# The spread cumulated decay as two products of split operands, in new work orders

## The diff under test

The log decay g is split on VectorE into a float32r part (g_hi) and the rest (g_lo). GpSimd builds a triangle from each, eight per tile, in float32r buffers; TensorE forms the cumulated decay as two float32r products with a float32r square of ones, added up in one bank. The square of ones is copied once at the start. The five lists of steps are newly ordered. Of the orders the core around the changed steps, GpSimd's list whole:

```diff
 PE_WORK
-part:3:2 sB:0 part:3:3 sA:1 part:4:0 part:4:1 sB:1 part:4:2 part:4:3 part:5:0 dcol part:5:1 part:5:2 D:1 part:5:3 D:0
-part:6:0 part:6:1 part:6:2 part:6:3 btok:0 part:7:0 pT:0 part:7:1 D:2 pT:1 part:7:2 G:2 part:7:3 part:8:0 G:1 btok:1
+part:3:2 part:3:3 sA:1 part:4:0 sB:1 part:4:1 part:4:2 part:4:3 part:5:0 dcol part:5:1 part:5:2 D:1 part:5:3 D:0
+part:6:0 part:6:1 btok:0 part:6:2 part:6:3 pT:0 part:7:0 part:7:1 pT:1 D:2 part:7:2 part:7:3 G:2 G:1 part:8:0 btok:1
 ACT_WORK
-hi:1:0 rstd hi:1:1 bkv hi:2:0 hi:3:0 hi:3:1 hi:4:0 hi:4:1 gx tap:2 hi:5:0 hi:5:1 hi:6:0 hi:6:1 tap:3 ex:0 ex:1 hi:7:0
+hi:1:0 bkv rstd hi:1:1 hi:2:0 hi:3:0 hi:3:1 hi:4:0 hi:4:1 gx tap:2 hi:5:0 hi:5:1 tap:3 hi:6:0 ex:0 hi:6:1 hi:7:0 eD:1
 DVE_WORK
-sBv:0 lo:5:1 out:4 sBv:1 mx:0 lo:6:0 conv:3:1 ndc lo:6:1 out:5 conv:3:0 pr:0 lmx:0 lo:7:0 lmx:1 out:6 lo:7:1 conv:0:0
+conv:2:1 sBv:0 out:4 sBv:1 mx:0 conv:3:1 lo:6:0 conv:3:0 ndc lo:6:1 out:5 lmx:0 pr:0 lo:7:0 lo:7:1 lmx:1 out:6 lo:8:0
 POOL_WORK
-pad:2 pad:3 ug:1 ug:0 pad:0 last:3 last:2 pad:1 ug:2 pad:4 last:0 pad:5 last:1 last:4 last:5 sl:0 sl:1 store:r2 sl:2
-sl:3 sl:4 sl:5 sl:6 sl:7 store:g1 store:btok store:lc store:r1 store:g2
+pad:2 ug:1 ug:0 pad:3 pad:0 pad:1 ug:2 last:3 last:2 last:0 last:1 last:4 pad:4 pad:5 last:5 sl:0 sl:1 sl:2 sl:3 sl:4
+sl:5 sl:6 sl:7 store:r2 store:g1 store:btok store:lc store:r1 store:g2
```

```diff
@@ -269,6 +268,7 @@
         ea = sb("ea", [P, H])
         dtb = sb("dtb", [P, H])
         spare = sb("spare", [P, 6])
+        ones_r = sb("ones_r", [P, P], F32R)
         rs = sb("rs", [P, 3])
         wt = sb("wt", [P, KD, QB])
 
@@ -312,7 +312,8 @@
 
 
 
-        B = []
+        g_hi, g_lo = sb("g_hi", [P, 3, H], F32R), sb("g_lo", [P, 3, H], F32R)
+        B, ug_hi, ug_lo = [], [], []
         for t in range(2):
             made = dict(vb0=vb0, kt0=kt0)
             if t == 1:
@@ -320,10 +321,21 @@
                     whi3 = third.enter_context(nc.sbuf_tensor("whi_third", [P, SLOT], F32R))
                 with ExitStack() as third:
                     prob = third.enter_context(nc.sbuf_tensor("prob", [P, 2, 576], F32))
+            with ExitStack() as split:
+                for n in "vb kt".split():
+                    if f"{n}{t}" not in made:
+                        split.enter_context(nc.sbuf_tensor(f"skip_{n}{t}", [P, H, P], F32))
+                for n in "aT Vt".split():
+                    split.enter_context(nc.sbuf_tensor(f"skip_{n}{t}", [P, H, P], F32))
+                ug_lo.append(split.enter_context(nc.sbuf_tensor(f"ug_lo{t}", [P, H, P], F32R))[:, :, :])
+                ug_hi.append(split.enter_context(nc.sbuf_tensor(f"ug_hi{t}", [P, H, P], F32R))[:, :, :])
             B.append({n: (made[f"{n}{t}"] if f"{n}{t}" in made else sb(f"{n}{t}", [P, H, P]))[:, :, :]
                       for n in "vb kt aT Vt U Us Vn".split()})
         B.append({n: sb(f"{n}2", [P, H, P])[:, :, :] for n in ("vb", "kt", "Vn")})
-        B[2].update({n: sb(f"{n}2", [P, H, DEC])[:, :, :] for n in ("U", "lm", "aT", "Ysb")}, Us=B[0]["Us"],
+        with ExitStack() as split:
+            ug_lo.append(split.enter_context(nc.sbuf_tensor("ug_lo2", [P, H, DEC], F32R))[:, :, :])
+        ug_hi.append(square(ug_hi[0], 0, DEC))
+        B[2].update({n: sb(f"{n}2", [P, H, DEC])[:, :, :] for n in ("aT", "U", "lm", "Ysb")}, Us=B[0]["Us"],
                     Vt=square(B[2]["Vn"], H * DEC, DEC))
         B[1].update(lm=sb("lm1", [P, H, P])[:, :, :], Ysb=sb("Ysb1", [P, H, DEC])[:, :, :])
         early = tmp[:, 0:4, :]
@@ -667,17 +679,16 @@
                                                    up[:, slot:slot + 2, end - PAD:end]), "last_kept" if s else None)
                     elif kind == "ug":
                         L = TILES[t][2]
-                        ug = B[t]["Us"]
                         pool.wait_ge(*S("gates_done", 1))
                         me.do(pool.memset(B[t]["Vt"][0:L, :, 0:L], 0.0))
                         if t == 2:
                             wait_filled(pool, ("D", 0))
-                            ug = square(ug, 0, DEC)
                         else:
                             me.do(pool.memset(joined(B[t]["Vn"]), 0.0))
                         for h in range(H):
-                            me.do(pool.tensor_scalar(ug[0:L, h, 0:L], C("utri", L, L), gt[0:L, G, t, h:h + 1], None,
-                                                     ALU.mult), "spread" if h == H - 1 else None)
+                            for n, (dst, src) in enumerate(((ug_hi[t], g_hi), (ug_lo[t], g_lo))):
+                                me.do(pool.tensor_scalar(dst[0:L, h, 0:L], C("utri", L, L), src[0:L, t, h:h + 1].bitcast(F32),
+                                                         None, ALU.mult), "spread" if n and h == H - 1 else None)
                     elif kind == "sl":
                         k = SPLIT_ORDER[t]
                         pool.wait_ge(*S("o_hi_done", t + 1))
@@ -934,7 +945,7 @@
                     if kind in PER_TILE:
                         c0, p0, L = TILES[t]
                         vb, kt, aT, Vt, U, Us, Vn, Ysb, lm = map(B[t].get, BUFFERS)
-                        ug, vn = Us if t < 2 else square(Us, 0, DEC), vn_of[t]
+                        vn = vn_of[t]
                         Wt, Wn = both(Vn, L)
                         Y32 = square(Ysb, 0, QB)
                         q = lambda h: qkv[:, h, p0:p0 + L]
@@ -961,8 +972,9 @@
                         fill(mm, step)
                     elif kind == "D":
                         pe.wait_ge(*S("spread", RANK["ug", t]))
-                        fill(pe.matmul(bank[:, 0:H * L].rearrange("p (h l) -> p h l", h=H), C("ones", L),
-                                       ug[0:L, :, 0:L], start=True, stop=True), step)
+                        to = bank[:, 0:H * L].rearrange("p (h l) -> p h l", h=H)
+                        pe.matmul(to, ones_r[0:L, :], ug_hi[t][0:L, :, 0:L], start=True, stop=False)
+                        fill(pe.matmul(to, ones_r[0:L, :], ug_lo[t][0:L, :, 0:L], start=False, stop=True), step)
                     elif kind == "G":
                         pe.wait_ge(*S("silu_done", keys_ready))
                         heads(step, L, L, k, k)
@@ -1706,6 +1718,8 @@
                 dve.wait_ge(x_in, count)
 
             V.memset(pT0[:, :], 0.0).then_inc(zeros_made, 1)
+            dve.wait_ge(ident_loaded, 16)
+            V.tensor_copy(ones_r[:, :], C("ones"))
             dve.wait_ge(par_turned, 1)
             V.tensor_copy(par_all[:, 0, 0:KD], psum[:, 7, 0:KD]).then_inc(par_turned, 1)
             dve.wait_ge(par_turned, 2)
@@ -1816,8 +1830,9 @@
                     elif kind == "g2":
                         dve.wait_ge(*S("gates_act", 1))
                         me.do(V.tensor_tensor(gt[:, AX:AX + 2], gt[:, AX:AX + 2], gt[:, RX:RX + 2], ALU.add))
-                        me.do(V.scalar_tensor_tensor(gt[:, G], gt[:, AX + 1], -1.0, per_tile(ea), ALU.mult, ALU.mult),
-                              "gates_done")
+                        me.do(V.scalar_tensor_tensor(gt[:, G], gt[:, AX + 1], -1.0, per_tile(ea), ALU.mult, ALU.mult))
+                        me.do(V.tensor_scalar(g_hi[:, :, :], gt[:, G], 1.0, None, ALU.mult))
+                        me.do(V.tensor_tensor(g_lo[:, :, :], gt[:, G], g_hi[:, :, :].bitcast(F32), ALU.subtract), "gates_done")
                     elif kind == "ndc":
                         key = ("dcol",)
                         wait_filled(dve, key)
```

More of the change, by code:

```diff
@@ L94 @@
 PE_WORK = work("""
-part:0:0 bkc part:0:1 stat part:0:2 part:0:3 part:1:0 part:1:1 part:1:2 part:1:3 tail sA:0 part:3:0 part:3:1 ba
-part:3:2 sB:0 part:3:3 sA:1 part:4:0 part:4:1 sB:1 part:4:2 part:4:3 part:5:0 dcol part:5:1 part:5:2 D:1 part:5:3 D:0
-part:6:0 part:6:1 part:6:2 part:6:3 btok:0 part:7:0 pT:0 part:7:1 D:2 pT:1 part:7:2 G:2 part:7:3 part:8:0 G:1 btok:1
-G:0 part:8:1 part:8:2 part:8:3 part:9:0 part:9:1 btok:2 part:9:2 oB:0 part:9:3 Y:2:2 Y:0:2 Z:0:2 Y:1:2 sB:2 Z:2:2 sB:3
-part:10:0 sA:2 sA:3 Y:2:4 part:10:1 Z:1:2 Y:0:4 kt:0 part:10:2 Y:1:4 Z:0:4 part:10:3 Z:2:4 part:11:0 part:11:1 pT:2
@@ L100 @@
[L100 to L104, removed]
@@ L105 @@
-proj:1:1 on:2 proj:0:2 Su:1 proj:1:2 proj:0:3 proj:1:3 proj:1:4 proj:0:4 proj:0:5 proj:0:6 proj:1:5 proj:1:6 proj:0:7
-proj:1:7 Su:2
+part:0:0 part:0:1 bkc stat part:0:2 part:0:3 part:1:0 part:1:1 part:1:2 part:1:3 sA:0 tail part:3:0 sB:0 part:3:1 ba
+part:3:2 part:3:3 sA:1 part:4:0 sB:1 part:4:1 part:4:2 part:4:3 part:5:0 dcol part:5:1 part:5:2 D:1 part:5:3 D:0
+part:6:0 part:6:1 btok:0 part:6:2 part:6:3 pT:0 part:7:0 part:7:1 pT:1 D:2 part:7:2 part:7:3 G:2 G:1 part:8:0 btok:1
+G:0 part:8:1 part:8:2 part:8:3 part:9:0 part:9:1 part:9:2 btok:2 oB:0 Y:2:2 Y:0:2 Z:0:2 sB:2 part:9:3 Y:1:2 sB:3 Z:2:2
@@ new lines @@
+part:10:0 sA:2 sA:3 Z:1:2 part:10:1 part:10:2 Y:2:4 part:10:3 Y:0:4 kt:0 Y:1:4 Z:0:4 Z:2:4 part:11:0 part:11:1 Y:0:8
+pT:2 pT:3 part:11:2 Z:1:4 Y:2:8 QK:2 Z:0:8 Y:1:8 part:11:3 oB:1 QK:0 Y:0:16 Z:1:8 QK:1 Z:2:8 Z:0:16 part:12:0 Y:1:16
```

(30 more changed lines are left out.)

## The program it belongs to

```python
def gdn_chunk(S, q, k, v, g, beta):
    L = q.shape[2]
    decay = jnp.cumsum(g, axis=-1)
    ...
    diff = decay[..., :, None] - decay[..., None, :]
    lmask = jnp.where(tril, jnp.exp(jnp.where(tril, diff, 0.0)), 0.0)
    kb = k * beta[..., None]
    a_low = jnp.where(strict, jnp.einsum('bhik,bhjk->bhij', kb, k) * lmask, 0.0)
    m = a_low + jnp.eye(L, dtype=jnp.float32)
    rhs = jnp.concatenate([v * beta[..., None], kb * jnp.exp(decay)[..., None]], axis=-1)
    sol = lax.linalg.triangular_solve(m, rhs, left_side=True, lower=True, unit_diagonal=True)
    ...
```

## Where the time went without the edit

| what | before |
|---|---|
| median of 3 runs | 1370.32 us (1369.37 to 1373.06) |
| the profiled execution's own time | 1371.87 us |
| its span | 1370.1 us |
| TensorE busy | 1351.1 us (99%) |
| VectorE busy | 815.0 us (59%) |
| ScalarE busy | 653.7 us (48%) |
| GpSimd busy | 124.4 us (9%) |
| granted TensorE clock, mean | 0.994 |

### One profiled run, no edit

How to read it: one execution, slowest core, us unless ns; L and a number is a source line. 1 busy time by engine, 2 the same in 40 slices (tenths; PEclk the granted TensorE clock), 3 DMA queues, 4 the chain that set the end, 5 groups by cost and what they waited for, 6 DMA issues and landing times.

```text
span 1370.1 us, 25567 instructions
## 1 busy us (share of the span) xinstructions
PE 1351.1 (99%) x10657; PEld 1314.9 (96%) x10657; DVE 815.0 (59%) x1026; ACT 653.7 (48%) x832; POOL 124.4 (9%) x186
## 2 busy tenths in 40 slices
PE   8999999999999999999999999999999999999997
PEld 7999999998898999999999999999989899999997
DVE  5555545498876655554555554456988765555432
ACT  6333334466687533333443333434766864333433
POOL 0200001030003200000120000013000040000010
PEclk9999999999999999999999999999999999999999
DMA  6744445533324544435565444555423244444452
GB/s 201 238 153 153 124 130 149 169 110 93 94 73 142 154 143 146 151 115 150 168 188 180 147 152 119 152 143 158 120 83 95 93 133 154 152 142 135 124 145 77
DMA packets 228028, 190.13 MB, mean 139 GB/s; under 512 B 6109, under 2 KB 225670, under 8 KB 227942
## 3 DMA queue, kind: packets, MB, share of 16 engines
q1 hardware_dynamic: 225278, 181.13, 43.5%
q0 software_dynamic: 2416, 7.55, 1.9%
q10 hardware_dynamic: 248, 0.27, 0.1%
HBM read 184.92 MB, written 5.59 MB: 139 GB/s over the span
## 4 chain that ended last, share of the span: by engine, by line
PE 93%; DVE 3%; ACT 2%; issue 0%; DMA 0%; POOL 0%; DVEq 0%; SPq 0%; ACTq 0%; POOLq 0%
PE psum L741 23%; PE psum L743 23%; PE psum L742 23%; PE psum L898 5%; PE psum L900 4%; PE psum L899 4%; PE psum L843 2%; PE psum L848 1%; PE psum L923 1%; PE psum L925 1%; PE psum L924 1%; DMA tok<-in_x_sample 0%; ACT lm L1414 0%; DVE Vn L1857 0%; PE psum L1017 0%
## 5 line engine op out<-in xcount | busy, mean ns | idle before, releaser
L1195 ACT ACTIVATE whi<-raw 128x2048 fp32r<-128x2048 f32 (+1 forms) x154 | 260.7, 1693 | 533.3 <-PE psum L743 527.8
L741 PE MATMUL psum<-hh,whi 128*128 128x320 f32 x1408 | 437.2, 311 | 3.5 <-DVE wlo L1596 3.2
L1596 DVE TENSOR_TENSOR wlo<-raw,whi 128x2048 fp32r<-128x2048 f32 (+1 forms) x154 | 310.8, 2018 | 217.8 <-ACT whi L1195 217.7
L742 PE MATMUL psum<-hl,whi 128*128 128x320 f32 x1408 | 436.2, 310 | 0.0
L743 PE MATMUL psum<-hh,wlo 128*128 128x320 f32 x1408 | 436.2, 310 | 0.0
L741 PEld LDWEIGHTS psum<-hh,whi 128*128 128x128 f32 x1408 | 265.4, 188 | 5.4 <-DVE wlo L1596 3.4
L742 PEld LDWEIGHTS psum<-hl,whi 128*128 128x128 f32 x1408 | 265.4, 188 | 0.1
L743 PEld LDWEIGHTS psum<-hh,wlo 128*128 128x128 f32 x1408 | 265.3, 188 | 0.0
L741 PE MATMUL psum<-act_hi,whi 128*128 128x320 f32 x704 | 217.9, 309 | 0.0
L742 PE MATMUL psum<-act_lo,whi 128*128 128x320 f32 x704 | 217.4, 309 | 0.0
L743 PE MATMUL psum<-act_hi,wlo 128*128 128x320 f32 x704 | 217.4, 309 | 0.0
(11 more groups left out here) (350 smaller groups left out, 1416.8 us busy)
## 6 DMA issues: line engine op xcount, KB each, us to landing
raw<-in_w_ffn_up SPq DMA_DIRECT2D x44, 1024.0 KB, 5.3
raw<-in_w_ffn_down SPq DMA_DIRECT2D x64, 704.0 KB, 4.7
raw<-in_w_ffn_gate SPq DMA_DIRECT2D x43, 1024.0 KB, 5.3
raw<-in_w_in SPq DMA_DIRECT2D x30, 1024.0 KB, 5.4
raw<-in_w_out SPq DMA_DIRECT2D x8, 1024.0 KB, 5.1
bias_copies<-bias_row POOLq DMA_DIRECT2D x2, 768.0 KB, 6.8
tok<-in_x_prompt SPq DMA_DIRECT2D x2, 512.0 KB
raw<-in_w_ffn_gate SPq DMA_DIRECT2D x2, 512.0 KB, 7.4
```

The lines of the kernel that those rows point to most:

```text
L741: pe.matmul(out, wh, hi[:, k0 + k, :], start=start and k == 0, stop=False)
L742: pe.matmul(out, wh, lo[:, slot[k] if slot else k0 + k, :], start=False, stop=False)
L1195: ins = A(whi[:, slot_of(u), 0:n], raw[:, u % RAW, 0:n], ACT.Copy)
L1596: V.tensor_tensor(wlo[:, s, 0:n], raw[:, u % RAW, 0:n], whi[:, s, 0:n].bitcast(F32), ALU.subtract).then_inc(lo_done, 1)
```

## Timing with the edit

Slower: a run takes 1.5% more time than it did.

The changed kernel takes 1391.32 us (median of 4 runs, 1390.04 to 1391.87), the kernel before 1370.09 us beside it: a ratio of 1.0149, interval 1.0132 to 1.0167. It is slower by 21 us.

What follows compares the result with a forecast made beforehand. The prediction took TensorE, busy for 1351.1 of 1370.1 us, to bound the kernel: 1370.3 less 2.0 for shorter products, plus 2 to 3 for a new wait, less about 1 for better order, gave 1370.0 us, range 1366.0 to 1374.5.

Steps and rivals of the forecast that it cites:

- The products become shorter by 0.4 us each: TensorE's cumulated decay: two split products hold it about 0.47 us instead of 0.85 us, saving 0.4 us per full tile.
- the 2.0 us that the forecast took off: Shorter decay products on TensorE: 0.4 us per full tile, 0.2 us for the short one, 1.0 us a layer.
- The padding ends near 293 us and TensorE waits 1 to 2 us for the next unit's split: GpSimd's third padding, behind eight triangles, delays ScalarE's tap and the next unit's split; TensorE waits 1 to 2 us a layer.
- The forecast's bill of 2 to 3 us for both layers: Time added to the sum for TensorE's new wait on the next unit's split behind the late padding: 2 to 3 us.
- The forecast's slower case: Late padding delays VectorE's nearly full queue by 3 us a layer, nothing won back: 1375 us; chance of slower 0.16.
- Less about 1 for better order: Other reordering, in the waits of the triangular solve: may win or lose 1 or 2 us; counted as about 1 us less.

## Afterwards

### Why the prediction was wrong

The forecast was 1370.0 us, no change that counts; the kernel took 1391.3 us. The main cause of the loss is the new order of two small steps: on GpSimd a padding of the convolution placed behind the triangles, which the change doubles, and on ScalarE half of the queries' SiLU placed ahead of the key norms and decay masks. With the padding alone put back in front the kernel took 1385.4 us, with the SiLU alone put back 1383.9 us, with both 1375.7 us; with all lists as before and the split products kept, 1371.1 us, the time of the kernel before.

- **The products become shorter by 0.4 us each: right in size, and worth nothing.** A pair holds TensorE for 0.47 us instead of 0.85 us. But the 2.0 us that the forecast took off did not reach the end: with the old lists the ratio to before is 0.9996 (0.9986 to 1.0005), and 2.0 us less would be 0.9985. In the profile of that kernel TensorE gained 0.8 us on the kernel before with the products of the two full tiles, and lost them 8 us later, where it waited 0.55 us for the low half of a unit. VectorE ended that half at 303.09 us, and in the kernel before at 303.17 us, where TensorE came to it at 303.46 us without a wait. So little room was left between the half and its use; the timelines of the kernel before show it, and TensorE's 99% share was taken instead as proof that its work alone counts.
- **The padding ends near 293 us and TensorE waits 1 to 2 us for the next unit's split: right about the wait, wrong about its price.** The padding ended at about 291.8 us, the tap began at 291.9 us (289.0 before), the low half of the split at 294.9 us, and TensorE stopped for 2.1 us. The forecast's bill of 2 to 3 us for both layers ended at that wait. The padding's late end also left VectorE idle for 3.7 us in a stretch where its list is nearly full (before, busy for 22.9 of the 25 us from 275 to 300 us), and what it then did late was waited for again: TensorE's waits for low halves and for band values, 7.6 us over both layers, fall to 1.5 us with the padding put back. That is worth 5.9 us, and 8.2 us where the SiLU is back too (1383.85 - 1375.70). The forecast's slower case, VectorE's whole queue 3 us later a layer, 1375 us, was this mechanism, though all slower outcomes together were given a chance of 0.16.
- **"Less about 1 for better order": this term had the wrong sign, and it is the largest error.** The new lists by themselves, with nothing of the split, made the kernel 14.1 us slower (1384.34 against 1370.20), so most of the loss needs no split products at all. ScalarE's new list was read for the tap only. One SiLU that moves from behind the masks to ahead of the key norms puts four loads of activation tables, 1.28 us each, into every layer, and three of them stand in the chain between the key norms' input and the masks. The masks began at 326.2 us, and at 321.7 us with the SiLU back. Putting it back is worth 7.5 us alone and 9.7 us beside the padding (1385.43 - 1375.70). The Trainium skill, "ScalarE: Activation LUTs", section "Table sets: the hidden batching unit", says that a logarithm and then an exponential need one load, since one set has both. This trace does not agree for what was built here: the logarithm's load at 321.54 us and the exponential's at 323.15 us are two, and the masks' load of the common set at 324.93 us is a third; the kernel asks for that set ahead of the decay's exponentials and of the masks, not ahead of the key norms.
- **The clock was left out.** TensorE was busy for 2.45 of 4 us before the fall, and then had 10.2 us a layer at 1.2 GHz in the profiled execution, where before it was 3.4 us. At that level the products of 320 columns start every 0.27 us instead of every 0.15 us (1006.53 and 1006.80 us in the kernel before). At up to twice the time for the same work this makes 2 x 6.8 / 2 = 6.8 us at most over both layers. TensorE's busy time rose by 5.0 us although the shorter products take off 1.9 us, so 6.9 us more went into the same work. The 5.0 us and 13.0 us of added idle time are the 18.0 us between the two profiled spans. Waits on TensorE can thus be paid for a second time, but they need not be: with both steps and two quarters of a unit put back, TensorE was busy for 2.51 of 4 us from 324 to 328 us, and the granted clock of that stretch and of the next five was 1.00. Executions of one kernel differ in this as well: with the padding alone put back, one with a mean granted clock of 0.994 took 1381.6 us, and three with 0.988 or 0.989 took 1385.3 to 1385.9 us.
- **What stays open.** With both steps back, 4.4 us over the kernel before remain (1375.70 - 1371.26). TensorE still waits for the band output's tokens and for the first level of the solve; giving it products to form there as before (1376.3 us) only moved its waits to other results of VectorE. Part of the rest can be placed: from the take of the retention queries to the last take of the output projection, every kernel with the new lists falls back by 1.9 to 2.1 us in the first layer and 1.2 to 1.4 us in the second, and the one with the old lists and the split products by 0.1 us. TensorE waits 0.7 us a layer there, in the output projection, for a low half that GpSimd forms (o_lo), in all kernels with the new lists and in none with the old. Which moved step costs this was not found; no run put one of these back.

### What to carry to other kernels

Where engines work through fixed lists, a step's price is not its length but whose list stops at it: follow a lengthened step on an idle engine (GpSimd was busy for 9%) to the next small step behind it in its list, and ask who waits for that one. On ScalarE, read a new order for the sequence of activation tables before anything else, and try to ask for the common table ahead of every step that can use it (no run here tried that). And a saving on the busiest engine counts only up to the next result of another engine that ends just ahead of its use: that room, 0.3 us here, shows in the timelines of both engines, and not in the busy share.

### What the runs showed of the hardware that was not expected

- A table load took 1.28 us on ScalarE, and the next activation began right behind it (321.54 + 1.28 = 322.82; it began at 322.83). The Trainium skill, "ScalarE: Activation LUTs", section "What ACT_TABLE_LOAD costs", gives the same 1283 ns for the load and a drain of about 1380 ns beside it; no such drain shows behind this load, nor ahead of the next one (322.83 + 0.31 = 323.14; it began at 323.15), and by these rows the price of a switch is 1.29 us.
- A triangle of 128x128 on GpSimd took 0.60 us in float32r, and 1.67 and 1.25 us where VectorE formed the low part of a unit from two operands in SBUF (281.30 to 283.79 us). VectorE's two took 2.49 us together, as without GpSimd beside them; GpSimd's two ended at 282.92 and 284.26 us, the second 0.5 us behind VectorE's second. The Trainium skill, "SBUF — State Buffer", section "SBUF: two separate sides", describes the pair of ports that the two engines share as a lock which the operation that starts first holds for a whole instruction. These rows fit the lock; that the first comer has it they do not show, since GpSimd's operation was recorded as begun 0.05 us earlier and was the one held up. The convolution steps just before them fit it less: they read two operands from SBUF too, and three took 1.83 us from 279.44 us (1.74 us from 293.14 us, with GpSimd idle), while the triangles beside them took 0.60 to 0.63 us.
- The time at the lower clock lay between none and 10.2 us a layer in the profiles of these kernels, and differed between layers that do the same work (with the old lists and the split products 6.9 us in the first layer and none in the second).
